# The squares of the two feed-forward pre norms are added up on GpSimd

**Profiler page.** How to read it: one execution, slowest core, us unless ns; L and a number is a source line. 1 busy time by engine, 2 the same in 40 slices (tenths; PEclk the granted TensorE clock), 3 DMA queues, 4 the chain that set the end, 5 groups by cost and what they waited for, 6 DMA issues and landing times.

```text
span 1890.1 us, 24466 instructions
## 1 busy us (share of the span) xinstructions
PE 1844.8 (98%) x9796; PEld 1580.9 (84%) x9796; DVE 1119.4 (59%) x1429; ACT 729.3 (39%) x867; POOL 32.6 (2%) x32
## 2 busy tenths in 40 slices
PE   8999999899999999999999999999999999999996
PEld 7898989789898888988788888887998788888885
DVE  6566665653635647357565454547689765454546
ACT  5666666533223332233342222224445642222222
POOL 2000000010000000000000000000000000000000
PEclk8999999999999999999999999999999999999998
DMA  4011111132122222211512222221467312222321
GB/s 181 23 68 68 44 44 46 45 123 79 68 89 78 89 81 78 75 67 67 200 48 89 99 101 89 92 108 67 112 179 186 127 45 100 100 89 92 108 89 45
DMA packets 24769, 168.96 MB, mean 89 GB/s; under 512 B 2688, under 2 KB 2944, under 8 KB 5248
## 3 DMA queue, kind: packets, MB, share of 16 engines
q1 hardware_dynamic: 23120, 156.51, 23.3%
q0 software_dynamic: 1584, 11.54, 3.0%
HBM read 154.40 MB, written 2.10 MB: 83 GB/s over the span
## 4 chain that ended last, share of the span: by engine, by line
PE 87%; DVE 7%; ACT 3%; issue 2%; DMA 1%; SPq 0%; DVEq 0%; ACTq 0%
PE psum L537 28%; PE psum L538 27%; PE psum L539 27%; PE psum L657 1%; DVE normed L1444 1%; PE psum L708 1%; PE psum L703 1%; ACT w_hi L986 1%; DMA w_raw<-in_units 1%; DVE z L1444 1%; DVE h L1471 1%; ACT std L986 0%; PE psum L613 0%; DVE w_lo L1438 0%; PE psum L628 0%
## 5 line engine op out<-in xcount | busy, mean ns | idle before, releaser
L537 PE MATMUL psum<-X_hi,w_hi 128*128 128x512 f32 (+1 forms) x1632 | 587.6, 360 | 3.6 <-DVE w_lo L1438 2.6
L539 PE MATMUL psum<-X_hi,w_lo 128*128 128x512 f32 (+1 forms) x1632 | 581.4, 356 | 0.0
L538 PE MATMUL psum<-X_lo,w_hi 128*128 128x512 f32 (+1 forms) x1632 | 581.3, 356 | 0.0
L986 ACT ACTIVATE w_hi<-w_raw 128x2048 fp32r<-128x2048 f32 x134 | 255.8, 1909 | 372.9 <-PE psum L539 363.6
L1438 DVE TENSOR_TENSOR w_lo<-w_raw,w_hi 128x2048 fp32r<-128x2048 f32 x123 | 281.6, 2290 | 132.2 <-ACT w_hi L986 132.2
L537 PEld LDWEIGHTS psum<-X_hi,w_hi 128*128 128x128 f32 x1632 | 306.5, 188 | 52.2 <-issue 4.6
L538 PEld LDWEIGHTS psum<-X_lo,w_hi 128*128 128x128 f32 x1632 | 307.0, 188 | 45.7 <-issue 2.4
L539 PEld LDWEIGHTS psum<-X_hi,w_lo 128*128 128x128 f32 x1632 | 306.5, 188 | 44.3
L1613 DVE TENSOR_TENSOR acc<-acc,psum 128x512 f32<-128x512 f32 x216 | 141.7, 683 | 58.8 <-PE psum L539 58.4
L537 PE MATMUL psum<-M_hi,w_hi 128*128 128x512 f32 x352 | 136.9, 389 | 0.0
L538 PE MATMUL psum<-M_lo,w_hi 128*128 128x512 f32 x352 | 136.9, 389 | 0.0
(11 more groups left out here) (296 smaller groups left out, 2631.6 us busy)
## 6 DMA issues: line engine op xcount, KB each, us to landing
w_raw<-in_units SPq DMA_DIRECT2D x140, 1024.0 KB, 4.8
w_lo<-w_raw POOLq DMA_DIRECT2D x11, 1024.0 KB, 7.0
h<-in_xfm SPq DMA_DIRECT2D x4, 528.0 KB, 6.2
h<-in_xfm SPq DMA_DIRECT2D x1, 2112.0 KB, 7.5
decay<-in_dec SPq DMA_DIRECT2D x4, 512.0 KB, 4.6
out<-h SPq DMA_DIRECT2D x4, 512.0 KB, 2.8
rot<-in_consts SPq DMA_DIRECT2D x1, 528.0 KB, 12.1
acc<-in_consts SPq DMA_DIRECT2D x1, 448.0 KB, 9.9
```

The source lines that it names most:

```text
L537: nc.tensor.matmul(dst, w2[0], x2[0], start=first, stop=False, skip_group_check=True)
L538: nc.tensor.matmul(dst, w2[0], x2[1], start=False, stop=False, skip_group_check=True)
L539: m = nc.tensor.matmul(dst, w2[1], x2[0], start=False, stop=last, skip_group_check=True)
L986: return nc.scalar.activation(out_, in_, f, **kw)
```

**Timings so far.**

- median of 3 runs: 1891.93 us (1891.38 to 1892.89)
- the profiled execution: 1891.92 us
- its span in the profile: 1890.1 us
- TensorE matmul busy: 1844.8 us (98%)
- VectorE busy: 1119.4 us (59%)
- ScalarE busy: 729.3 us (39%)
- GpSimd busy: 32.6 us (2%)
- chain that ended last: PE 87%, DVE 7%, ACT 3%, issue 2%, DMA 1%

**Computes.**

```python
def rmsnorm(x, g):
    y = xf * lax.rsqrt(jnp.mean(xf * xf, axis=-1, keepdims=True) + NORM_EPS)
    return (y * g.astype(jnp.float32)).astype(x.dtype)

    mix = hybrid_mixer(rmsnorm(h, norm_mix_pre[l]), w_in[l], w_ret_out[l], w_sb_out[l], w_out[l])
    h = h + rmsnorm(mix, norm_mix_post[l])
    ff = swiglu(rmsnorm(h, norm_ffn_pre[l]), w_ffn_in[l], w_ffn_out[l])
    h = h + rmsnorm(ff, norm_ffn_post[l])
```

**Change tried.** The adds of tiles 1 to 6 move from VectorE's stream to GpSimd's, ahead of GpSimd's clearing of acc. The semaphore `sq_added` counts them as before.

```diff
@@ -526,6 +526,12 @@
                     pool.wait_ge(w_neg_ready, u - ADDED[0] + 1)
                     pool.dma_start(as_f32(w_lo[u % 2][:, :]), w_raw[u % 2][:, :], accum_op=ALU.add)\
                         .then_inc(w_lo_added[u % 2], 16)
+            norm = 4 * n + 2
+            for k in range(1, DT - 1):
+                pool.wait_ge(sq_done, DT * norm + k + 1)
+                if k > 1:
+                    pool.wait_ge(sq_added, DT * norm + k - 1)
+                nc.gpsimd.tensor_tensor(h_sq[:, :], h_sq[:, :], sq[:, k % 2, 0:SEQ], ALU.add).then_inc(sq_added, 1)
             pool.wait_ge(post_done, (2 * n + 1) * DT)
             nc.gpsimd.memset(acc[:, :, :], 0.0).then_inc(acc_zero, 1)
 
@@ -1493,8 +1499,6 @@
                 dve.wait_ge(x_hi_ready, DT * s + k + 1)
                 stt(X_lo[:, k, META:FULL], h[:, k, META:FULL], g_col(pre, k), as_f32(X_hi[:, k, META:FULL]),
                     ALU.mult, ALU.subtract).then_inc(x_lo_ready, 1)
-                if 1 < k:
-                    add_squares(n + 1, k - 1)
             norm_add(n, s - 1, post, lambda k: split(k - 1) if k else None)
             split(DT - 1)
             split_lo(at, 1)
```

**Outcome.** New time over old: 1.0022, so close to no change.

| | before | changed |
|---|---|---|
| median of 20 runs each | 1892.97 us | 1896.63 us |
| ratio | | 1.0022, 95% interval 1.0015 to 1.0028 |
| the profiled execution | 1891.92 us | 1897.77 us |
| its span in the profile | 1890.1 us | 1895.7 us |
| TensorE matmul busy | 1844.8 us | 1848.9 us |

A forecast was written before the change was run, and what follows sets the result against it. The prediction took TensorE, busy for 98% of the span, to bound the kernel. VectorE's lost adds lay in slack, so the change summed to 0, with a few tenths for interfering adds: 1892.2 us, range 1890.9 to 1895.3.

The forecast's parts named there:

- TensorE bounds the stretch, and the adds on VectorE are in slack: In both first-weight feed-forward stretches TensorE waits only for the first X_lo, 0.7 us; VectorE's lost adds, 8.2 us, gain nothing.
- An add on GpSimd takes 1.3 us, GpSimd keeps up, and its sum is ready over 5 us early: GpSimd's add, estimated from its memset at 1.3 us against a tile every 2.65 us; sum ready by about 962.
- A few tenths for adds that get in VectorE's way, at the second and third tiles: A few tenths of a us lost at the second and third tiles, where VectorE leads by 0.9 and 1.6 us.
- The way to slower: turns at the memory, 1902.5 us at 2 us an add, about 1894 us at 1.3, with 3.3 us of slack: GpSimd and VectorE alternate; at 2 us an add TensorE stalls 5.3 us per feed-forward; chance of over 0.2% slower 0.12.
- the prediction's own slack: At the last tile of each feed-forward: last X_lo done at 961.50, matmuls start about 964.8, slack 3.3 us.

**Why the prediction was wrong: GpSimd's adds stop VectorE, and TensorE's lead was 1.8 us, not 3.3.**

The main cause of the 4.2 us: each of the twelve 512-column adds on GpSimd holds VectorE's next operation, one with two inputs in SBUF, for 1.04 us (1.78 us in place of 0.74). VectorE makes a tile of X_lo with three operations that take 2.05 us together; with a hold they take 3.09 us. TensorE's matmuls of a tile take 2.72 us, and so it waits for X_lo at tiles 1 to 6. From its first matmul to the sum of the squares it takes 2.20 and 2.16 us more in the two feed-forwards.

- *TensorE bounds the stretch, and the adds on VectorE are in slack.* Right, and shown: with GpSimd's adds cut to 16 columns, which frees VectorE of its 8.2 us of adds, the kernel took 1892.27 us, ratio 0.9995 (0.9986 to 1.0004), and TensorE's stretch was 21.86 us as before.
- *An add on GpSimd takes 1.3 us, GpSimd keeps up, and its sum is ready over 5 us early.* The adds' rows are 1.84 and 1.50 us long, but each add began beside an operation of VectorE that was just starting or still running, and part of the row is the wait for it: from the start of VectorE's next operation, the one that is held, to the end of the add it is 1.21 to 1.24 us (947.99 to 949.22, 949.70 to 950.93). So the estimate was near for the work and low for the whole row, and the conclusion held: the sum was ready 7.6 us before TensorE asked. GpSimd's own lateness costs nothing. What costs is the 1.04 us in which VectorE stands still.
- *A few tenths for adds that get in VectorE's way, at the second and third tiles.* This is the step that failed. It let the two engines work side by side but for chance meetings, and put next to nothing into the sum for it; in the traces VectorE was held at every one of the twelve adds. Six times 1.04 us is 6.2 us of VectorE per feed-forward, where it had given up six adds of 0.60 us from start to start. With GpSimd's adds cut to 16 columns and six operations of 1.07 us put into VectorE's stream in place of the holds, the kernel took 1897.76 us, ratio 1.0027 (1.0018 to 1.0036): VectorE's delay alone makes all of the loss.
- *The way to slower: turns at the memory, 1902.5 us at 2 us an add, about 1894 us at 1.3, with 3.3 us of slack.* The mechanism was right and was given too small a chance. Its slack was read off the wrong tile. The last X_lo (tile 7) follows X_lo of tile 6 by only 1.26 us before and 0.88 after, so its lead of 3.3 us says little. These are X_lo of tile 6 and TensorE's first matmul of that tile in the kernel before:

```profile
959.49 0.74 DVE L1444 SCALAR_TENSOR_TENSOR X_lo<-h,vec,X_hi 128x512 fp32r<-128x512 f32 x1
...
962.07 0.39 PE L537 MATMUL psum<-X_hi,M_hi 128*128 128x512 f32 x1
```

X_lo was done at 960.23 and TensorE came at 962.07, a lead of 1.8 us. Up to that X_lo VectorE loses six holds, 6.2 us, and is rid of four adds, 2.4 us: 3.8 us later against 1.8 of lead, a stall of 2.0 us per feed-forward. Measured from TensorE's first matmul, that of tile 6 came 2.04 us later than before (18.45 against 16.41 us); the rest of the 2.20 us came in the tile's own matmuls, which lay a little wider apart (last section). By the prediction's own slack a hold of 1.04 us would have cost nothing (6.2 us less the 3.4 of five adds taken off is 2.8, less than 3.3). Its sum also took an add off VectorE at 0.68 us, the length of its row, though the next operation starts 0.60 us after the add does.

- *Range 1890.9 to 1895.3 us.* The median was 1896.63. The range left room for a price of 1.3 us with the wrong slack (1894.1 us), and none for the same price with the right one (six times 1.3, less 2.4 and 1.8, is 3.6 us per feed-forward, 1899.1 us), nor for the measured hold (2.0 us each, 1895.9 us).

Not every work of GpSimd holds VectorE. In the kernel before, its memset of acc, 3.54 us long from 959.63, only writes, and the X_lo and the add of VectorE inside it took 0.75 and 0.68 us, as everywhere. That it is GpSimd's reads that hold fits this, but no run here changed the reads alone. Nor is it the data: adds by GpSimd of two tiles of h whose sum nobody used, beside all of VectorE's own adds, held VectorE for 1.05 to 1.07 us each and cost 9.5 us (1902.69 us, ratio 1.0050).

The Trainium skill, SBUF — State Buffer, section "Who interferes with whom", states this rule: a VectorE instruction with two SBUF inputs contends with a GpSimd instruction that reads SBUF, not with one that only writes, and the ports that the two share are an exclusive lock. The traces here agree, with 1.78 for 0.74 us beside an add, 0.75 and 0.68 us unchanged beside the memset, and the hold on whichever operation came second. No VectorE operation with a single SBUF input ran beside an add here. The Trainium skill, GPSIMD Engine Reference, section "Performance versus the Vector engine", gives 4497 ns for an add of 2048 float32 columns on GpSimd; a quarter of it is an estimate of 1.12 us for 512 columns, beside the 1.21 to 1.24 us from the start of the held operation to the end of the add, and the hold of 1.04 us.

**What to carry to other kernels.**

An engine's free time is not worth filling if its work stops a neighbour: before moving an elementwise operation to GpSimd, see whether VectorE has two-input operations in that stretch, add a hold for each operation moved (here about 2 ns a column of an add) to VectorE's time per tile, and compare that with the pace of the engine that it feeds. Here that is 2.05 + 1.04 against 2.72 us, slower, and with half the width 2.05 + 0.46 against 2.72, free. And read the slack at each tile of a pipeline, not at the last: the tile at which the delay exceeds the lead the most decides (here tile 6, 3.8 against 1.8 us), and the first thing to ask is whether there is anything to gain (here VectorE without any adds gained nothing).

**What the runs showed of the hardware.**

- The hold grows with GpSimd's width: 0.07 us at most for 16 columns, 0.43 and 0.49 for 256, 1.04 for 512, about 2 ns a column. It is shorter than the add: the held operation goes on about 0.2 us before the add's row ends (1.04 of 1.21 to 1.24 us).
- When VectorE's operation is already running, it is GpSimd that waits. A 512-column add that started with the tensor_tensor of h took 1.84 us, one that started some 0.27 us before VectorE's next operation took 1.50, and the tensor_tensor its usual 0.69. In the run with 16-column adds, five of the first feed-forward's six took 0.55 or 0.77 us beside an operation of VectorE at its usual length; the one that got in first took 0.22 us, and there it was the tensor_tensor of h that took 0.76 us in place of 0.69.
- After each short pause TensorE's next matmuls were about 0.232 us apart (ten steps from 953.27 to 955.59 us) and not 0.227 (eleven steps from 951.19 to 953.69 us in the kernel before), at a granted clock of 1.00 in both stretches. It is the same with the delays made on VectorE and GpSimd's adds cut to 16 columns, so it is not the doing of GpSimd's wide adds. Why it is so stays open.
